# Four query products ahead of the retrieval's first value row, twelve woven, and half rows on VectorE in a sixth head

## The diff under test

It does two things. `AHEAD` goes from 6 to 4: four query products stand before the first row, and the other twelve are woven into the heads 0 to 5, two to a head, where ten were woven into the heads 0 to 4. As `scores_after` is worked out from it, the scores of head 2 + h come after head h's rows, where those of head 3 + h did. And `shared` runs over six heads: VectorE also adds the lower half of v for the eight odd rows of the sixth head.

```diff
-    KB, NQ, AHEAD = 1024, 2 * PH, 6
+    KB, NQ, AHEAD = 1024, 2 * PH, 4
...
-    shared = [n for n in range(5 * PT) if n < PT or n % 2 == 1]
+    shared = [n for n in range(6 * PT) if n < PT or n % 2 == 1]
```

## What the kernel has to compute

```python
def peer_ffn(h, peer_wq, peer_subkeys, peer_u, peer_v):
    ...
        q = (hb @ peer_wq).reshape(B, Q_BLOCK, PEER_HEADS, 2, PEER_HALF)
        s = jnp.einsum('bqhpd,hpnd->bqhpn', q, peer_subkeys)
        vals, idx = lax.top_k(s, PEER_TOPK)
        combo = vals[..., 0, :, None] + vals[..., 1, None, :]
        ids = idx[..., 0, :, None] * PEER_KEYS + idx[..., 1, None, :]
        ...
        top_s, pos = lax.top_k(combo, PEER_TOPK)
        expert = jnp.take_along_axis(ids, pos, axis=-1)
        g = jax.nn.softmax(top_s, axis=-1)
        u_sel = peer_u[expert]
        a = jax.nn.gelu(jnp.einsum('bqhkd,bqd->bqhk', u_sel, hb))
        v_sel = peer_v[expert]
        return jnp.einsum('bqhk,bqhkd->bqd', g * a, v_sel)
```

## Baseline

| | before |
|---|---|
| time, median of 3 | 3365.44 us (3362.11 to 3369.93) |
| profiled execution: its own time, its span | 3367.17 us, 3365.4 us |
| TensorE matmul busy | 3012.6 us (90%) |
| VectorE busy | 2430.1 us (72%) |
| ScalarE busy | 1392.1 us (41%) |
| GpSimd busy | 713.0 us (21%) |
| mean granted TensorE clock | 0.96 |
| DMA moved | 905.93 MB, mean 269 GB/s |

### Its profile

One profiled execution on the slowest core, in us unless ns is written; L12 is line 12 of the kernel. 1 busy time (PEld: TensorE's weight loads), 2 busy tenths in 40 slices (PEclk: granted clock), 3 DMA queues, 4 the chain that ended last, 5 costly groups with the idle time before them and its releaser, 6 DMA issues. The chain is left out here.

```text
span 3365.4 us, 35225 instructions
## 1 busy us (share of the span) xinstructions
PE 3012.6 (90%) x11968; PEld 1988.2 (59%) x11968; DVE 2430.1 (72%) x4830; ACT 1392.1 (41%) x2332; POOL 713.0 (21%) x583
## 2 busy tenths in 40 slices
PE   7999988887788777777789999999899999969999
PEld 4676633333333333333357898777788888857777
DVE  4888678777777777777759765555789888964665
ACT  2344222222222222222234333444588888853764
POOL 0000144444444444444410000000121222100000
PEclk9998989999988999999899999999999999989999
DMA  7423499999999999999962111343899999931112
GB/s 295 138 76 101 178 374 415 417 408 420 418 407 421 421 408 417 417 419 409 418 256 82 59 56 45 101 170 108 322 363 375 373 369 375 371 125 63 57 45 76
DMA packets 163767, 905.93 MB, mean 269 GB/s; under 512 B 27137, under 2 KB 27649, under 8 KB 71810
## 3 DMA queue, kind: packets, MB, share of 16 engines
q0 software_dynamic: 84000, 549.52, 39.8%
q1 hardware_dynamic: 79586, 354.11, 28.8%
HBM read 896.71 MB, written 31.99 MB: 276 GB/s over the span
## 5 line engine op out<-in xcount | busy, mean ns | idle before, releaser
L256 PE MATMUL peer_acc<-peer_uv,peer_diag 128*128 128x512 f32 x1952 | 959.3, 643 | 257.0 <-ACT peer_diag L308 254.6
L256 PEld LDWEIGHTS peer_acc<-peer_uv,peer_diag 128*128 128x128 f32 x1952 | 389.4, 205 | 806.2 <-issue 459.6
L435 DVE CUSTOM_DVE_ANT_0 peer_uv<-peer_uv,firsts_h 128x1024 f32<-128x1024 f32 x512 | 626.8, 1226 | 321.0 <-DMA peer_uv<-in_peer_uv,peer_experts 319.6
L213 POOL DMA_INDIRECT peer_uv<-in_peer_uv,peer_experts x512 | 590.2, 1153 | 1117.3 <-PE peer_acc L256 684.6
L3146 DVE TENSOR_TENSOR slotted_low<-slotted_raw,slotted_high 128x2048 fp32r<-128x2048 f32 x192 | 434.2, 2288 | 64.3 <-ACT slotted_high L3091 64.1
L3091 ACT ACTIVATE slotted_high<-slotted_raw 128x2048 fp32r<-128x2048 f32 x192 | 365.7, 1920 | 58.4 <-PE slotted_h L3044 47.8
L308 ACT ACTIVATE peer_diag<-all_consts,peer_weights 128x128 f32<-128x128 f32 x512 | 165.1, 390 | 313.6 <-DVE peer_weights L416 305.6
L299 ACT ACTIVATE peer_act_in<-peer_act_in 128x4 f32<-128x4 f32 (+2 forms) x131 | 26.8, 205 | 628.5 <-DVE peer_act_in L435 628.5
L3044 PE MATMUL slotted_h<-slotted_high,slotted_xT_high 128*128 128x512 f32 x512 | 203.1, 397 | 0.6 <-DVE slotted_xT_low L3153 0.6
L3044 PE MATMUL slotted_h<-slotted_high,slotted_xT_low 128*128 128x512 f32 x512 | 200.2, 391 | 0.0
L3044 PE MATMUL slotted_h<-slotted_low,slotted_xT_high 128*128 128x512 f32 x512 | 199.6, 390 | 0.0
(11 more groups left out here) (786 smaller groups left out, 5694.2 us busy)
## 6 DMA issues: line engine op xcount, KB each, us to landing
slotted_raw<-in_moe_w SPq DMA_DIRECT2D x192, 1024.0 KB, 7.3
mixers_raw<-in_w_in SPq DMA_DIRECT2D x56, 512.0 KB, 3.3
firsts_ada_raw<-in_w_ada_later SPq DMA_DIRECT2D x64, 256.0 KB, 2.7
third_raw<-in_w_in SPq DMA_DIRECT2D x30, 512.0 KB, 3.3
firsts_raw<-in_w_in SPq DMA_DIRECT2D x28, 512.0 KB, 3.5
firsts_ada_first<-in_w_ada_first SPq DMA_DIRECT2D x8, 1024.0 KB, 18.0
peer_uv<-in_peer_uv,peer_experts POOLq DMA_INDIRECT x512, 11.3
ffn_w_raw<-in_peer_wq SPq DMA_DIRECT2D x10, 512.0 KB, 8.4
```

The source lines that it names most:

```text
L213: pool.indirect_dma_start(uv[:, n % R, :, :].rearrange("p a d -> p (a d)"), None, A["peer_uv"], bass.IndirectOffsetOnAxis(ap=experts[:, si ...
L256: mm = nc.tensor.matmul(acc[t % 2][j][:, :], diag[:, n % 4, :], uv[:, n % R, 1, j * BANK:(j + 1) * BANK], start=(n == first), stop=(m == E ...
L435: nc.vector.tensor_tensor_reduce(uv[:, n % R, 0, :], uv[:, n % R, 0, :], h2[:, t, :], 1.0, 0.0, ALU.mult, ALU.add, act_in[:, side, i:i + 1 ...
```

## Forecast, written ahead of the run

The gathers were taken to bound the kernel where the change acts. A stop eats the early start, five longer turns add 35 us and the buffers return about 6: +29 us, 3394 us, range 3377 to 3411 us.

## Timing with the edit

The edit cost 1.2% of the run time.

The kernel after took 3402.07 us (median of 6, 3398.66 to 3403.96) against 3363.64 us (median of 6) for the kernel before: a ratio of 1.0115, 95% interval 1.0104 to 1.0126, so 38.4 us slower. The profiled execution took 3403.96 us, with a span of 3402.2 us, 36.8 us over the span before. Over that span TensorE was busy for 3005.2 us, VectorE for 2435.3, ScalarE for 1392.3 and GpSimd for 707.2, hardly other than before; the DMA packets and bytes are the same to the last digit.

What follows compares the result with a forecast made beforehand.

Steps and rivals of the forecast that it cites:

- The gathers bound here, with a hole at the start: From 440 to 640 us, DMA share 1.00; from 430 to 450 us 0.72, losing 5.6 us; rows would start 7.5 us sooner.
- the first stop: At the keys after the first head's rows, VectorE would stand 8 us awaiting scores, which eats the early start.
- The size of a turn: Keys of head 2 to those of head 7: 48.3 us a head instead of 41.3, five turns, +35 us.
- The first and the last: Within a turn: TensorE starts rows 9.65 us after keys begin; about 2 us more bring the scores to VectorE.
- The mis-sized term: TensorE's work for a head within each turn, put at 36.7 us.
- The 36.7 us: TensorE's need for a head within each turn, from 177.59 of 200 us busy, over 41.3 us.
- Ten buffers give back about 6 us: The ten buffers stand full at each stop, so about 6 us are taken back at the end.
- The half rows on VectorE: The sixth head's half rows take TensorE time out of the last turn; already in the sum.
- The rival, ten buffers that ride out the stops: Gathers stay unbroken, only the hole at the start goes: 3360 us; within 0.2% had a chance of 0.04.

## Looking back

### Why the prediction was right

**The main cause.** The change costs 38.4 us (3402.07 against 3363.64 us, ratio 1.0115, 1.0104 to 1.0126) because the scores of a head are now made behind the rows of the head just ahead of its keys, where there had been a whole head between them. VectorE, which works in order, stops at the keys of the heads 2 to 7, for 6.3 us at the first and 9.6 us at each of the other five, and waits for a copy that stands behind all of TensorE's rows and products of the head before; the weights that TensorE needs for its next rows stand behind those keys. The order alone shows it: with the score matmuls and their copies moved one place later and everything else as before, the kernel took 3396.73 us, 33 us over the kernel before. And with all of the change in place but the products put into the first half of each head, so that the scores come six rows sooner, it took 3366.69 us: the loss was gone.

**The gathers bound here, with a hole at the start.** Right: the DMA share was 1.00 before, and the change fills the hole (430 to 450 us) from 0.72 to 0.96. VectorE's wait behind the last products ahead is gone, and TensorE's first value row begins 6.1 us sooner (429.99 us before), where 7.5 had been forecast:

```profile
423.86 2.07 PE L256 MATMUL peer_acc<-peer_uv,peer_diag 128*128 128x512 f32 x2 [10.11 <-ACT peer_diag L308]
```

That this start is eaten at once by the first stop was nearly right: the keys of head 2 began 3.0 us sooner (461.28 against 464.27), after a stop of 6.3 us where 8 had been forecast.

**The size of a turn.** A turn runs from the start of one head's keys to the start of the next's. Forecast were 48.3 us a turn against 41.3, +35 us over five turns; measured 50.0 against 41.0, +45. The sum was 9.65 us from the keys to TensorE's first row, 36.7 us of TensorE work and 2 us to bring the scores. The first and the last held: 9.66 us, and 1.85 us from the last product to the next keys in the first turn. The mis-sized term is TensorE's. From its first row to its last product it took 39.8 us in the first turn and 37.9 to 38.4 us in the other four, in the kernel after (length, then TensorE's busy time; TensorE's granted clock is the third number from the end, as a share of full speed; then DMA share and GB/s):

```profile
470.94:510.73 39.79, 37.88 (x80) 16.12 (x80) 24.94 (x53) 8.65 (x22) 18.56 (x16) 0.92 0.90 357
522.24:560.58 38.34, 37.83 (x80) 16.12 (x80) 24.94 (x53) 8.66 (x22) 19.43 (x16) 0.92 0.83 325
572.10:610.03 37.93, 37.07 (x80) 15.74 (x80) 24.76 (x53) 8.65 (x22) 17.67 (x16) 0.95 0.85 340
621.54:659.97 38.43, 37.68 (x80) 16.11 (x80) 24.85 (x53) 8.65 (x22) 16.99 (x16) 0.93 0.87 341
671.48:709.45 37.97, 36.87 (x80) 15.60 (x80) 24.95 (x53) 8.66 (x22) 17.68 (x16) 0.95 0.86 340
```

That is 38.5 us on average: 37.5 busy and 1.0 idle. The 36.7 us were the busy time of a stretch, so the sum put waits inside a turn at nothing; the first turn has one of 1.91 us, for the weights of four later rows:

```profile
501.88 1.98 PE L256 MATMUL peer_acc<-peer_uv,peer_diag 128*128 128x512 f32 x4 [1.91 <-ACT peer_diag L308]
```

The other 0.8 us are longer work, and the clock bears on it. The stretches of the kernel after through the first stop, and one behind the second:

```profile
461.00:471.00 10.00, 0.06 (x1) 0.06 (x1) 9.41 (x32) 0.97 (x4) 0.00 (x0) 0.62 1.02 421
471.00:474.00 3.00, 3.00 (x4) 1.45 (x5) 2.89 (x8) 0.76 (x3) 0.00 (x0) 0.50 0.91 380
474.00:478.00 4.00, 4.00 (x7) 1.46 (x6) 3.86 (x13) 0.00 (x0) 1.00 (x2) 0.62 0.33 92
478.00:512.00 34.00, 31.41 (x76) 13.67 (x74) 18.12 (x34) 8.43 (x20) 17.91 (x15) 1.00 0.97 388
...
522.08:525.58 3.50, 3.34 (x4) 1.51 (x5) 3.40 (x8) 0.98 (x4) 0.00 (x0) 0.50 0.07 30
```

Behind 10 us without work TensorE ran at 0.50 of its clock (1.2 of 2.4 GHz), at the first stop and at the second, and its first row and product took 3.78 and 1.91 us where later ones of the same shape take 1.88 and 1.02. The Trainium skill's page "TensorE: Matmul & The Clock Gate" (Part 1: The HAM clock gate) says the default state is throttled and activity releases it; the trace agrees, with 0.50 behind both stops and 1.00 from 478 us on, when TensorE had its rows again. But slow rows are not new. The 36.7 us had been taken from a stretch of the kernel before whose mean clock was 0.93, and there a row behind a much shorter wait was slow too:

```profile
485.16 3.28 PE L256 MATMUL peer_acc<-peer_uv,peer_diag 128*128 128x512 f32 x4 [2.39 <-ACT peer_diag L308]
```

So only the difference counts, and how much of the 0.8 us is the clock was not measured by itself.

**Ten buffers give back about 6 us.** Held: the delay was 42.0 us at the keys of head 7 and 36.9 us one head later. The stretches through the first stop show why the buffers save no more: the DMA goes on at 421 GB/s through it, since gathers issued earlier are still landing, and runs dry afterwards (0.33 of its share, 92 GB/s, from 474 to 478 us), because in between no row was added that would free a buffer: GpSimd gathered nothing from 461 to 474 us (x0 in the first two of those rows). Behind the second stop the DMA fell further, to 0.07 of its share (30 GB/s). The sum as measured is +45.0 - 3.0 - 5.1 = +36.9 us, and the spans differ by 36.8.

**The half rows on VectorE.** That those of the sixth head only take TensorE time out of the last turn was right. With half rows in six heads and nothing else changed the kernel took 3364.90 us (ratio 1.0004, 0.9994 to 1.0013); with four products ahead and without them it took 3403.38 us, where the last turn grew from 49.5 to 55.7 us and the end didn't move measurably.

**The rival, ten buffers that ride out the stops (3360 us).** It fell: the gathers broke off behind a stop. Nor was the filled hole worth the 5 us that this rival gives it. With the products in the first half of each head, so that these six stops go and the hole stays filled, the time was 1.0009 (0.9999 to 1.0018) of the kernel before. The gathers of that kernel moved 406 GB/s from 396 to 760 us, and those of a kernel that kept the hole (half rows in a sixth head alone) 405: a full DMA share brought hardly more bytes, and why is not settled.

### What to carry to other kernels

Where a change moves work earlier or later by a place, write down for each consumer how much other work lies between the producer and it in each engine's own program: here taking away one head of slack made two engines with time to spare wait for each other, which cost more than the hole that was filled. Where an engine's queue mixes the next step's preparation with this step's work, put the producer well ahead of the step's end; six rows were enough here, with the same work in the same heads. The Trainium skill's page "Perfetto Trace Analysis" (Optimization Strategy) says that the same gap, repeating on the engine that should be saturated, can mean that there isn't enough SBUF or PSUM for the next tile. Here 10.1 us repeated on TensorE, the busiest engine, at five heads in a row, behind VectorE's 9.62 us; VectorE's stops and the loss went away with a new order and the same ten buffers, so look at the releaser before adding buffers.

### What the runs showed of the hardware

The granted clock was back at 1.00 in the stretch from 478 to 512 us, after TensorE had taken up its rows at 470.94 us. The first two rows and their products, start to start, took 7.42 us (470.94 to 478.36) where the next two took 4.29 us (478.36 to 482.65):

```profile
478.36 1.88 PE L256 MATMUL peer_acc<-peer_uv,peer_diag 128*128 128x512 f32 x4
...
482.65 1.88 PE L256 MATMUL peer_acc<-peer_uv,peer_diag 128*128 128x512 f32 x4
```

So, against rows at the full clock, one stop of 10 us cost TensorE about 3 us on top of the stop itself.
